# Summing the modulation products on VectorE, with the low parts of the feed-forward weights on GpSimd

## The chip, the core and the metric

One core of one Trainium2 chip runs the whole program. The metric is device microseconds of one execution: the median of three timed runs is 2607.32 us (2606.67 to 2611.72).

## The reference, cut to what matters

Two blocks in float32 over 256 tokens of x and 256 of a context (512 together, 1024 features). The vector c (and c_ctx for the context) gives, through one large product per layer, the shifts, scales and gates with which every norm and every residual addition is modulated. That product is what the change moves.

```python
def _modulation(s, w, b):
    m = s @ w + b
    return m.reshape(s.shape[0], N_MOD, 1, D_MODEL)

def _modulate(h, shift, scale):
    return _rms_norm(h) * (1.0 + scale) + shift

def _swiglu(h, w_in, w_out):
    g, u = jnp.split(h @ w_in, 2, axis=-1)
    return (jax.nn.silu(g) * u) @ w_out
...
    for layer in range(DEPTH):
        mod = _modulation(sc, ada_w[layer], ada_b[layer])
        modc = _modulation(scc, ada_w[layer], ada_b[layer])
        h = h + 0.5 * mod[:, 2] * _swiglu(_modulate(h, mod[:, 0], mod[:, 1]),
                                          ffn_w_in[layer, 0], ffn_w_out[layer, 0])
...
        mod_x = jnp.split((jax.nn.silu(c) @ w_mod[l] + b_mod[l])[:, None, :], N_MOD_2, axis=-1)
```

There are 9 sections of 1024 outputs in each of two layers and 6 in the second block: 24 sections. In order the program is: feed-forward, even mixer (a gated scan and a spatial gate), feed-forward, feed-forward, odd mixer (window attention), a feed-forward on x alone, then the second block (a mixer of attention and a state-space scan, and a gated convolution feed-forward). The first three feed-forwards run on all 512 tokens; they are called the wide ones here.

## The kernel before, in words

Python code composes a list of steps (`compose`), and each engine's function for a step issues its instructions in the order of that list; each engine works in order, and waits for semaphores of the others. Nothing else reorders the work.

*Weights.* Every large matrix is read once, in chunks of up to 128 x 2048 float32 (1 MB), by SP's DMA queue into four raw slots taken in turn (`load_ahead`, L240). A chunk of a product is split into a high part by ACT (`split_hi`, L1801) and a low part, the raw value minus the high part, by DVE (`split_lo`, L2000) or, where `low_on_pool` is set, by POOL (L2428). The two parts lie in one of three split slots; up to four chunks are prepared ahead (`prepare_ahead`, L295). The raw slot is free once the low part is made. `project` (L453) then multiplies: three products (high by high, low by high, high by low) of 128x128 by 128x512 for each pair of tiles, all under L1472.

*Feed-forward* (`hidden`, L561). 22 inward steps, each one chunk: 48 products give gate and up banks; ACT and DVE make silu(gate) times up (L1839, L2037) and split it (L1844, L2042). After 11 or 12 of them come four pairs of outward steps (36 and 30 products), whose results DVE adds to h with a gate (`add_gated`, L1988). The first two inward chunks go together, so 20 single inward steps and 8 outward pairs make a wide feed-forward.

*Modulation.* A section's weights (1024 x 1024) are four chunks of 1 MB, 96 in all, that share the four raw slots but are not split. `side_step` (L328) takes one chunk: PE multiplies it by silu(c) in 16 small products (`mod_rows`, out 32x256), ACT copies the rows out (L1806), PE turns them at the next side step (two transposes, L1481, `mod_turn`), and DVE sums the groups and adds the bias (L2005, L2007). Side steps stand ahead of every inward and outward product of a wide feed-forward until no section is left, and beside the scan of the even mixer. 8 chunks run at the start (`first_ffn`), 28, 14 and 24 in the three wide feed-forwards, 22 beside the scan. `finish_side` (L354) runs what is left after a feed-forward.

```python
        def inward(j):
            found = {}
            self.side_step()
            self.project(w_in[0], w_in[1] + j, KD, 2 * P, n, lambda k: self.n_parts(k, n), ready,
                         lambda t, bank, m: found.__setitem__(t, (bank, m)))
            gated(j, found)
```

Of the kernel before, what the change touches and what calls it, by code (L numbers as in the profile page):

```python
# [16 lines left out]
P = 128  # L17
# [169 lines left out]
class Plan:  # L187


    def __init__(self, mem, dram, order):  # L190
# [14 lines left out]
        self.side, self.side_open = [], None  # L205
# [21 lines left out]
    def interleave(self, items, every=1, side=0, beside=iter(())):  # L227
        items, active = iter(items), []
        for n in count():
# [7 lines left out]
            self.side_step(side)  # L237
# [87 lines left out]
    def modulation(self, name, at, pair, dest, bias, sections):  # L325
        self.side += [(name, at, sec, q, pair, dest, bias) for sec in sections for q in range(D // 256)]

    def side_step(self, n=1):  # L328
        for _ in range(n):
            if not self.side:  # L330
                return
            name, first, sec, q, pair, dest, bias = self.side.pop(0)
            i, landed, raw, _ = self.next_chunk(name, first + sec * 4 + q, CHUNK, parts=False)
            bank, bank_freed = self.banks.take()
            row, row_freed = self.temps.take()
            self.add("mod_rows", i=i, landed=landed, w=raw.rearrange("p (k n) -> p k n", k=KD), pair=pair, bank=bank,
                     bank_freed=bank_freed, row=row, row_freed=row_freed)
            self.done_with(i, ("mod_rows", i))
            self.banks.give(bank, ("mod_row", i))
            self.end_side()  # L340
            at = sec * KD + 2 * q
            self.side_open = (i, row, dest[:, at:at + 2, :], self.vec(bias[0], bias[1] + at, 2))

    def end_side(self):
        if self.side_open is None:
            return
        i, row, out, bias = self.side_open
        self.side_open = None
        bank, freed = self.banks.take()
        self.add("mod_turn", i=i, row=row, bank=bank, freed=freed, out=out, bias=bias)  # L350
        self.temps.give(row, ("mod_turned", i))
        self.banks.give(bank, ("mod_sum", i))

    def finish_side(self):  # L354
        while self.side:
            self.side_step()
        self.end_side()
# [90 lines left out]
    def mod_scale(self, dest, sec):  # L448
        return lambda k, s: dest[:, sec * KD + k, s:s + 1]
# [111 lines left out]
    def hidden(self, w_in, w_out, n, ready, gate, finish, found=None):  # L561
# [19 lines left out]
        def outward(half):  # L581
            tiles = list(range(half * (KF // 2), (half + 1) * (KF // 2)))
            parts = [tiles[0:6], tiles[6:11]]
            for q in range(D // 256):
                banks = None
                for i, part in enumerate(parts):
                    self.side_step()
# [5 lines left out]
                                         first=i == 0, last=i == 1, banks=banks)  # L593
            for j in tiles:
                self.a_free[placed[j][0]] = ("product", len(self.asked) - 1, 1)

        half = KF // 2
        if found is None:
            self.side_step()
# [13 lines left out]
        outward(1)  # L613

    def first_ffn(self, dest):
        n, per = TOK, D // 256
        self.split_ahead = 1
        ready, found = [], [{}, {}]
        norm = self.norm_steps(self.mod_scale(dest, 1), self.mod_scale(dest, 0), n, ready, True)
# [3 lines left out]
        def scale_shift(q):  # L623
            self.side = [("ada", 0, sec, q, 0, dest, ("ada_b", 0)) for sec in (1, 0)]
            self.finish_side()
# [13 lines left out]
        self.modulation("ada", 0, 0, dest, ("ada_b", 0), [2, 3, 4, 5, 6, 7, 8])  # L639
        halved = []  # L640

        def finish(k, bank, m, final):
            if not halved:
                halved.append(True)
# [2030 lines left out]
```

## Time and profile before

| what | value |
|---|---|
| median of 3 runs | 2607.32 us (2606.67 to 2611.72) |
| profiled execution, its own time | 2606.33 us |
| its span in the trace | 2604.5 us |
| PE, DVE, ACT, POOL busy | 94%, 45%, 38%, 9% |
| chain of waits by engine | PE 86%, DVE 7%, ACT 4%, issue 3% |
| modulation products on PE (x1536) | 105.8 us busy, 396 ns each, pipelined four at a time |
| low parts on DVE (x205), on POOL (x46) | 411.5 us, 179.9 us |
| mean HBM traffic | 128 GB/s |

Busy times overlap between engines, and the matmuls of PE overlap each other: the time that a group of products takes is read from the start of its first to the start of the next group. The chain of waits is followed back from the last instruction, so an engine's share of it is time that ended something. The profiled execution is 1.0 us under the median.

### The profile page before, as it was taken

How to read it: one execution, taken by the hardware profiler on the slowest of the kernel's cores; microseconds unless marked ns; L12 is line 12 of the kernel's file. 1: busy time of each engine (PE TensorE's matmuls, PEld its weight loads, DVE VectorE, ACT ScalarE, POOL GpSimd, SP SyncE). 2: the span in 40 equal slices, each digit the busy share in tenths (PEclk: the TensorE clock that was granted, in tenths of full speed). 3: DMA queues.
4: the chain of work that ended last, by engine and by line, in shares of the span. 5: the costliest groups of instructions: out<-in, count | busy, mean ns of one | idle time of the engine just before them, and what ended most of it. 6: DMA issues, size and time to landing. Idle time of an engine off the chain costs nothing.

```text
span 2604.5 us, 35355 instructions
## 1 busy us (share of the span) xinstructions
PE 2459.0 (94%) x14874; PEld 2003.8 (77%) x14874; DVE 1161.2 (45%) x1954; ACT 983.0 (38%) x1545; POOL 227.5 (9%) x82
## 2 busy tenths in 40 slices
PE   7999999999889999999999999989989978988997
PEld 4777777887657778877777877479978856777997
DVE  3322334345654233334323335835554486633664
ACT  4222223334333222223212223644444644654543
POOL 0000000001000000000000003020003562123000
PEclk8999999999989999999999999989999988998998
DMA  7445443224424442224445232025542201113452
GB/s 272 179 163 202 184 152 107 97 80 170 153 101 158 177 170 101 69 87 167 167 181 202 107 114 100 23 98 172 187 143 102 84 1 50 49 50 112 160 195 84
DMA packets 53072, 336.62 MB, mean 129 GB/s; under 512 B 5681, under 2 KB 7729, under 8 KB 21041
## 3 DMA queue, kind: packets, MB, share of 16 engines
q1 hardware_dynamic: 52912, 334.35, 35.8%
q8 instruction: 118, 1.93, 0.3%
q14 instruction: 42, 0.34, 0.0%
HBM read 333.28 MB, written 1.05 MB: 128 GB/s over the span
## 4 chain that ended last, share of the span: by engine, by line
PE 86%; DVE 7%; ACT 4%; issue 3%; DMA 0%; DVEq 0%; SPq 0%; POOL 0%; ACTq 0%
PE bank L1472 84%; PE bank L1481 2%; DVE temp L1988 1%; DVE column L2261 1%; ACT w_hi L1801 1%; DVE w_lo L2000 0%; DMA h<-tokens 0%; DVE temp L2277 0%; DVE l_q L2252 0%; DVE h L1988 0%; DVE temp L2248 0%; ACT y_hi L1844 0%; DVE e_short L2219 0%; ACT temp L1819 0%; DVE temp L2376 0%
## 5 line engine op out<-in xcount | busy, mean ns | idle before, releaser
L1472 PE MATMUL bank<-n_hi,w_hi 128*128 128x512 f32 (+1 forms) x2312 | 819.7, 355 | 30.5 <-DVE w_lo L2000 11.1
L1472 PE MATMUL bank<-n_hi,w_lo 128*128 128x512 f32 (+1 forms) x2312 | 808.9, 350 | 0.0
L1472 PE MATMUL bank<-n_lo,w_hi 128*128 128x512 f32 (+1 forms) x2312 | 808.6, 350 | 0.0
L2000 DVE TENSOR_TENSOR w_lo<-raw,w_hi 128x2048 fp32r<-128x2048 f32 (+3 forms) x205 | 411.5, 2010 | 659.6 <-ACT w_hi L1801 659.5
L1801 ACT ACTIVATE w_hi<-raw 128x2048 fp32r<-128x2048 f32 (+3 forms) x251 | 419.8, 1675 | 571.3 <-DMA raw<-ffn_in 253.6
L1472 PEld LDWEIGHTS bank<-n_hi,w_hi 128*128 128x128 f32 x2312 | 445.1, 193 | 93.7 <-issue 22.1
L1472 PEld LDWEIGHTS bank<-n_hi,w_lo 128*128 128x128 f32 x2312 | 444.3, 192 | 56.1
L1472 PEld LDWEIGHTS bank<-n_lo,w_hi 128*128 128x128 f32 x2312 | 445.4, 193 | 52.4
L2428 POOL TENSOR_TENSOR w_lo<-raw,w_hi 128x2048 fp32r<-128x2048 f32 (+2 forms) x46 | 179.9, 3913 | 2114.2 <-ACT w_hi L1801 2114.2
L1472 PE MATMUL bank<-a_hi,w_hi 128*128 128x512 f32 (+1 forms) x880 | 308.2, 350 | 0.0
L1472 PE MATMUL bank<-a_hi,w_lo 128*128 128x512 f32 (+1 forms) x880 | 305.3, 347 | 0.0
L1472 PE MATMUL bank<-a_lo,w_hi 128*128 128x512 f32 (+1 forms) x880 | 305.1, 347 | 0.0
L1472 PEld LDWEIGHTS bank<-a_hi,w_hi 128*128 128x128 f32 x880 | 166.6, 189 | 26.6 <-issue 6.7
L1472 PEld LDWEIGHTS bank<-a_hi,w_lo 128*128 128x128 f32 x880 | 166.6, 189 | 21.1
L1472 PEld LDWEIGHTS bank<-a_lo,w_hi 128*128 128x128 f32 x880 | 166.8, 189 | 19.9
L1844 ACT ACTIVATE a_hi<-temp 128x512 fp32r<-128x512 f32 (+1 forms) x110 | 60.1, 546 | 301.9 <-DVE temp L2037 276.1
L2037 DVE TENSOR_TENSOR temp<-temp,bank 128x512 f32<-128x512 f32 (+1 forms) x88 | 54.4, 618 | 179.8 <-PE bank L1472 174.9
L1481 PEld LDWEIGHTS bank<-matrices,temp 128*128 128x128 f32 (+1 forms) x456 | 50.4, 144 | 81.8 <-issue 42.5
L1472 PE MATMUL bank<-raw,silu_c 128*32 128x256 f32 x1536 | 105.8, 396 | 6.4 <-DMA raw<-ada 3.5
L1481 PE MATMUL bank<-matrices,temp 128*128 128x128 f32 (+1 forms) x456 | 84.0, 294 | 23.1 <-DVE temp L2277 15.5
L1988 DVE SCALAR_TENSOR_TENSOR h<-bank,mod,h 128x256 f32<-128x256 f32 x152 | 66.0, 479 | 77.6 <-PE bank L1472 77.5
L2042 DVE TENSOR_TENSOR a_lo<-temp,a_hi 128x512 fp32r<-128x512 f32 (+1 forms) x110 | 64.4, 586 | 75.0 <-ACT a_hi L1844 75.0
(334 smaller groups left out, 2450.0 us busy)
## 6 DMA issues: line engine op xcount, KB each, us to landing
raw<-ffn_in SPq DMA_DIRECT2D x88, 1024.0 KB, 6.9
raw<-ada SPq DMA_DIRECT2D x72, 1024.0 KB, 4.9
raw<-ffn_out SPq DMA_DIRECT2D x32, 768.0 KB, 5.0
raw<-mod SPq DMA_DIRECT2D x24, 1024.0 KB, 4.9
raw<-up SPq DMA_DIRECT2D x22, 1024.0 KB, 4.8
raw<-ffn_out SPq DMA_DIRECT2D x32, 640.0 KB, 4.3
raw<-even_in SPq DMA_DIRECT2D x12, 1024.0 KB, 4.9
raw<-mix_out SPq DMA_DIRECT2D x8, 1024.0 KB, 4.7
```

The source lines that it names most:

```text
L1472: return pe.e.matmul(out, lhs, rhs, start=start, stop=stop, skip_group_check=True)
L1481: return pe.e.transpose(out, x, ident[0:x.shape[0], 0:x.shape[0]])
L1801: run(out, raw, ACT.Copy).then_inc(*up("w_hi", i))
L1844: run(hi, t, ACT.Copy).then_inc(*up("part_hi", id))
L1988: return stt_(out=out, in0=a, scalar=scalar, in1=b, op0=op0, op1=op1)
L2000: tt_(out, raw, hi.bitcast(F32), ALU.subtract).then_inc(*up("w_lo", i))
L2037: tt_(t, t, u, ALU.mult).then_inc(*up("gated", id))
L2042: tt_(lo, t, hi.bitcast(F32), ALU.subtract).then_inc(*up("part_lo", id))
L2261: dve.e.tensor_reduce(top, bank[:, :], AX.X, ALU.max).then_inc(*up("soft_max"))
L2428: tt_(out, raw, hi.bitcast(F32), ALU.subtract).then_inc(*up("w_lo_pool", i))
```

## The change

The first two sections (8 chunks, `rows_now`) stay on PE as they were. The other 22 sections (88 chunks) are laid out anew on the host: a chunk now holds four of the eight row tiles of one half (512 columns) of a section. For each chunk DVE multiplies the raw weights by silu(c), a value per partition, and adds them up (`mod_part`): two accumulators of 128x512 (one for c, one for c_ctx), eight operations a chunk. After a section's four chunks PE sums four accumulators over the partitions with a block of ones (`mod_total`), ACT copies the 128x512 result, PE turns it (four transposes), and DVE adds the bias. The total comes three side steps after the last chunk, the turn one later; there are eight accumulators, so two sections can be open.

A side step now stands after the product of each of the 20 single inward steps, and after the first product of each outward pair: 28 chunks per wide feed-forward, in all three. None stand beside the scan. The four chunks that are left run in `finish_side` after the third one. In the wide feed-forwards `low_on_pool` is set, and POOL makes the low parts.

```diff
     def side_step(self, n=1):
         for _ in range(n):
+            self.move_sections()
             if not self.side:
                 return
...
+            if half == 0:
+                self.opened[b] = ([self.accs.take() for _ in range(2)], i)
+            self.add("mod_part", i=i, before=before, landed=landed, w=raw.rearrange("p (k n) -> p k n", k=4),
+                     c=[[self.mem["silu_c"][:, pair, 4 * half + k, s:s + 1] for s in range(2)] for k in range(4)],
+                     accs=self.opened[b][0])
+            self.done_with(i, ("mod_part", i, 3, 1))
...
+    def move_sections(self, every=False):
+        for x in list(self.sections):
+            x["age"] += 1
+            if x["age"] == 3 or every and x["age"] < 3:
...
+                self.add("mod_total", id=x["id"], bank=bank, freed=freed, accs=x["accs"], row=x["row"], row_freed=row_freed)
...
+            if x["age"] == 4 or every:
...
+                self.add("mod_turn", i=x["id"], row=x["row"], bank=bank, freed=freed, out=x["out"], bias=x["bias"], many=4)
...
     def finish_side(self):
         while self.side:
             self.side_step()
-        self.end_side()
+        self.move_sections(True)
...
         def inward(j):
             found = {}
-            self.side_step()
             self.project(w_in[0], w_in[1] + j, KD, 2 * P, n, lambda k: self.n_parts(k, n), ready,
                          lambda t, bank, m: found.__setitem__(t, (bank, m)))
+            self.side_step()
             gated(j, found)
...
                 for i, part in enumerate(parts):
-                    self.side_step()
...
+                    if i == 0:
+                        self.side_step()
+                    else:
+                        self.move_sections()
...
+        self.low_on_pool = n == TOK
...
         outward(1)
+        self.low_on_pool = False
...
+    def mod_total(id, bank, freed, accs, **_):
+        pe.wait_ge(*at("mod_part", id, 3, 1))
+        pe.wait_ge(*at(*freed))
+        for g, (acc, _) in enumerate(accs):
+            m = mm(bank[32 * g:32 * g + 32, :], ones[:, 0:32], acc[:, :], True, True)
+        m.then_inc(*up("mod_total", id))
...
+    def mod_part(i, before, landed, w, c, accs):
+        dve.wait_ge(*at(*landed))
...
+        for k in range(4):
+            for s, (acc, _) in enumerate(accs):
+                if before is None and k == 0:
+                    m = ts_(acc[:, :], w[:, k, :], c[k][s], None, ALU.mult)
+                else:
+                    dve.wait_ge(*(at("mod_part", i, k - 1, s) if k else at("mod_part", before, 3, s)))
+                    m = stt(acc[:, :], w[:, k, :], c[k][s], acc[:, :], ALU.mult, ALU.add)
+                m.then_inc(*up("mod_part", i, k, s))
```

The scan's `interleave` loses its side steps, and its working tiles lie where the accumulators lie, so they wait for the last total before it. The other differences are names and bookkeeping.

**DVE, one inward step of the third feed-forward.** Names: `raw` a raw slot, `w_hi` and `w_lo` a split slot, `acc` an accumulator, `temp` silu(gate), `bank` PSUM. Before:

```order
L2000 TENSOR_TENSOR w_lo2_77<-raw1_69,w_hi2_74 128x2048
L2037 TENSOR_TENSOR temp1_85<-temp1_85,bank2 128x512
L2042 TENSOR_TENSOR a_lo_67<-temp1_85,a_hi_66 128x512
L2005 TENSOR_REDUCE mod_2_95<-bank0 128x4
L2007 TENSOR_TENSOR mod_2_95<-mod_2_95,vectors_91 128x4
```

The change, at the same place (of the eight operations of a chunk the third pair, like the second and the fourth, is left out):

```order
L2063 TENSOR_SCALAR acc2_92<-raw2_70,silu_c_104 128x512
L2063 TENSOR_SCALAR acc3_93<-raw2_70,silu_c_104 128x512
L2040 SCALAR_TENSOR_TENSOR acc2_92<-raw2_70,silu_c_104,acc2_92 128x512
L2040 SCALAR_TENSOR_TENSOR acc3_93<-raw2_70,silu_c_104,acc3_93 128x512
...
L2040 SCALAR_TENSOR_TENSOR acc2_92<-raw2_70,silu_c_104,acc2_92 128x512
L2040 SCALAR_TENSOR_TENSOR acc3_93<-raw2_70,silu_c_104,acc3_93 128x512
L2110 TENSOR_TENSOR temp0_84<-temp0_84,bank4 128x512
L2115 TENSOR_TENSOR a_lo_67<-temp0_84,a_hi_66 128x512
L2073 TENSOR_TENSOR mod1_102<-bank6,vectors_99 128x16
```

The reduction, its bias and the low part are gone from each step; eight operations on a whole raw chunk stand there, ahead of the multiply of silu, and once in four steps the bias of a whole section (`mod1` from `bank6`).

**DVE, from the last addition to h of the third feed-forward to the odd mixer's norm.** Before, with one modulation chunk's end in between:

```order
L1988 SCALAR_TENSOR_TENSOR h_63<-bank5,mod1_94,h_63 128x256 x2
L2005 TENSOR_REDUCE mod_2_95<-bank2 128x4
L2007 TENSOR_TENSOR mod_2_95<-mod_2_95,vectors_91 128x4
L2016 RECIPROCAL column4_102<-column4_102 128x4
L1988 SCALAR_TENSOR_TENSOR temp5_89<-h_63,mod1_94,bank3 128x256 x2
L1988 SCALAR_TENSOR_TENSOR temp0_84<-h_63,mod1_94,bank3 128x256 x2
L1988 SCALAR_TENSOR_TENSOR n_lo_65<-temp5_89,mod1_94,n_hi_64 128x256 x2
```

The change, of whose four chunks the first (`raw3`), the end of the second (`raw0`) and of the third (`raw1`) are shown:

```order
L2040 SCALAR_TENSOR_TENSOR h_63<-bank2,mod1_102,h_63 128x256 x2
L2063 TENSOR_SCALAR acc4_94<-raw3_71,silu_c_104 128x512
...
L2040 SCALAR_TENSOR_TENSOR acc5_95<-raw3_71,silu_c_104,acc5_95 128x512
L2052 TENSOR_TENSOR w_lo0_75<-raw3_71,w_hi0_72 128x2048
L2063 TENSOR_SCALAR acc6_96<-raw0_68,silu_c_104 128x512
...
L2052 TENSOR_TENSOR w_lo1_76<-raw0_68,w_hi1_73 128x2048
L2040 SCALAR_TENSOR_TENSOR acc4_94<-raw1_69,silu_c_104,acc4_94 128x512
...
L2040 SCALAR_TENSOR_TENSOR acc5_95<-raw1_69,silu_c_104,acc5_95 128x512
L2052 TENSOR_TENSOR w_lo2_77<-raw1_69,w_hi2_74 128x2048
L2040 SCALAR_TENSOR_TENSOR acc6_96<-raw2_70,silu_c_104,acc6_96 128x512
...
L2073 TENSOR_TENSOR mod_2_103<-bank3,vectors_99 128x16
L2089 RECIPROCAL column4_110<-column4_110 128x4
```

Four chunks' sums now stand ahead of the norm's RECIPROCAL, and between them three low parts of the odd mixer's chunks, each from the raw slot that the sum before it used.

**SP's loads at that place.** The change:

```order
L1483 DMA raw3_71<-mod_2 128x2048
L1483 DMA raw0_68<-mod_2 128x2048
L1483 DMA raw1_69<-mod_2 128x2048
L1483 DMA raw2_70<-mod_2 128x2048
L1483 DMA raw3_71<-odd_kv 128x2048
L1483 DMA raw0_68<-odd_kv 128x2048
L1483 DMA raw1_69<-odd_q 128x2048
```

The loads of the odd mixer's first three chunks come behind the four modulation chunks, into the slots of the first three of these; before, they came straight behind the feed-forward's last chunks.

## Rows read from the trace of the kernel before

**Rows 1.** Page: span, PE's line of part 1, part 4's shares by engine.
```profile
span 2604.5 us, 35355 instructions
...
PE 2459.0 (94%) x14874; PEld 2003.8 (77%) x14874; DVE 1161.2 (45%) x1954; ACT 983.0 (38%) x1545; POOL 227.5 (9%) x82
...
PE 86%; DVE 7%; ACT 4%; issue 3%; DMA 0%; DVEq 0%; SPq 0%; POOL 0%; ACTq 0%
```

**Rows 2.** Busy time by stretch: length, then each engine's us and instructions, PEclk, DMA share, GB/s.
```profile
892.30:904.60 12.30, 12.30 (x69) 9.52 (x68) 2.89 (x4) 3.10 (x4) 0.00 (x0) 1.00 0.47 171
991.92:1100.72 108.80, 108.80 (x482) 90.09 (x480) 34.89 (x30) 28.78 (x29) 0.00 (x0) 1.00 0.25 86
187.59:205.38 17.79, 17.79 (x104) 13.41 (x103) 3.27 (x7) 3.78 (x6) 0.00 (x0) 1.00 0.55 200
574.00:731.00 157.00, 143.51 (x1231) 112.76 (x1230) 94.99 (x232) 58.48 (x144) 16.50 (x6) 0.99 0.47 168
```

**Rows 3.** Timeline of PE, a modulation step between inward products: start, length, line, operation.
```profile
891.01 1.07 PE L1472 MATMUL bank<-raw,silu_c 128*32 128x256 f32 x16
892.01 0.44 PE L1481 MATMUL bank<-matrices,temp 128*128 128x128 f32 x2
892.20 0.48 PE L1472 MATMUL bank<-n_hi,w_hi 128*128 128x512 f32 x1
```

**Rows 4.** Chain of waits, 574 to 731 us (beside the scan): shares by line.
```profile
by line: PE bank L1472 69.7%; issue 6.1%; PE bank L1481 4.4%; DVE e_short L2219 3.6%; DVE w_plain L2162 1.9%; DVE n_lo L2042 1.6%; DVE e_short L2172 1.4%; DVE e_short L2217 1.2%; ACT e_short L1908 1.1%; DVE e_vb L2224 1.1%; DVE temp L2162 1
```

**Rows 5.** Timeline of PE, sums of squares between outward products.
```profile
410.51 1.05 PE L1472 MATMUL bank<-temp,matrices 128*32 128x512 f32 x4
411.49 0.50 PE L1472 MATMUL bank<-a_hi,w_hi 128*128 128x512 f32 x1
```

**Rows 6.** Groups by line and form: count, busy us, mean ns, idle before, releasers.
```profile
L1988 DVE SCALAR_TENSOR_TENSOR n_lo<-temp,mod,n_hi 128x256 fp32r<-128x256 f32 x112 | 49.1, 482 | 1.0 <-ACT n_hi L1829 1.0
L1988 DVE SCALAR_TENSOR_TENSOR h<-bank,mod,h 128x256 f32<-128x256 f32 x152 | 66.0, 479 | 77.6 <-PE bank L1472 77.5
L1988 DVE SCALAR_TENSOR_TENSOR temp<-bank,vectors,temp 128x510 f32<-128x510 f32 x36 | 26.9, 748 | 12.0 <-ACT temp L1856 11.0
L2037 DVE TENSOR_TENSOR temp<-temp,bank 128x512 f32<-128x512 f32 x66 | 45.1, 684 | 130.3 <-PE bank L1472 130.3
L2042 DVE TENSOR_TENSOR a_lo<-temp,a_hi 128x512 fp32r<-128x512 f32 x66 | 45.7, 692 | 50.7 <-ACT a_hi L1844 50.7
L2000 DVE TENSOR_TENSOR w_lo<-raw,w_hi 128x2048 fp32r<-128x2048 f32 x121 | 277.0, 2290 | 410.2 <-ACT w_hi L1801 410.1
L2428 POOL TENSOR_TENSOR w_lo<-raw,w_hi 128x2048 fp32r<-128x2048 f32 x31 | 142.8, 4611 | 1691.6 <-ACT w_hi L1801 1691.6
L1801 ACT ACTIVATE w_hi<-raw 128x2048 fp32r<-128x2048 f32 x152 | 289.6, 1907 | 322.3 <-DMA raw<-ffn_in 253.6 <-PE bank L1472 65.4 <-DMA raw<-even_in 3.2
L1839 ACT ACTIVATE temp<-bank 128x512 f32<-128x512 f32 x66 | 38.5, 583 | 60.9 <-PE bank L1472 60.8
```

**Rows 7.** Timelines of DVE (three) and POOL (last), odd mixer.
```profile
1593.28 0.43 DVE L2252 TENSOR_TENSOR o_k<-temp 128x256 f32<-128x256 f32 x1
1593.62 0.42 DVE L2247 TENSOR_TENSOR temp<-bank,stage 128x256 f32<-128x256 f32 x1
1594.48 4.88 DVE L2252 TENSOR_TENSOR o_k<-temp 128x256 f32<-128x256 f32 x1
1594.45 4.62 POOL L2428 TENSOR_TENSOR w_lo<-raw,w_hi 128x2048 fp32r<-128x2048 f32 x1 [3.22 <-ACT w_hi L1801]
```

**Rows 8.** Answer on DMA issues: count, KB each, median us from issue to landing.
```profile
raw<-mod SPq DMA_DIRECT2D x24, 1024.0 KB, 4.9
```

**Rows 9.** Timelines of DVE (first) and PE, third feed-forward into the odd mixer.
```profile
1566.43 0.88 DVE L1988 SCALAR_TENSOR_TENSOR h<-bank,mod,h 128x256 f32<-128x256 f32 x2 [1.71 <-PE bank L1472]
1567.67 1.46 PE L1472 MATMUL bank<-temp,matrices 128*32 128x512 f32 x4
1575.28 0.76 PE L1472 MATMUL bank<-n_hi,w_hi 128*128 128x512 f32 x1 [2.69 <-DVE n_lo L1988]
```

More of the change, by code:

```diff
@@ L204, in __init__ @@
         self.a_free, self.a_next = [START] * A_SLOTS, 0
-        self.side, self.side_open = [], None
+        self.accs = Buffers(mem["accs"])
+        self.side, self.sections, self.opened, self.there = [], [], {}, set()
         self.squares = []
@@ L321, in return_split, with modulation, need @@
             self.split_free.append((s, freed))
-    def modulation(self, name, at, pair, dest, bias, sections):
-        self.side += [(name, at, sec, q, pair, dest, bias) for sec in sections for q in range(D // 256)]
+    def modulation(self, name, at, pair, dest, bias, sections, ones, halves):
+        self.side += [(name, (at + sec) * 4 + 2 * half + b, b, half, sec, pair, dest, bias, ones, halves)
+                      for sec in sections for half in range(2) for b in range(2)]
+    def need(self, dest, sec):
+        while (dest.name, sec) not in self.there:
+            if self.side:
+                self.side_step()
+            else:
+                self.move_sections(True)
@@ L328, in side_step @@
     def side_step(self, n=1):
         for _ in range(n):
+            self.move_sections()
             if not self.side:
                 return
[L332 to L337, printed above, removed]
@@ L338, in side_step @@
-            self.done_with(i, ("mod_rows", i))
-            self.banks.give(bank, ("mod_row", i))
-            self.end_side()
[L341 to L352, printed above, removed]
+            name, at, b, half, sec, pair, dest, bias, ones, halves = self.side.pop(0)
@@ new lines, in side_step @@
+            i, landed, raw, _ = self.next_chunk(name, at, CHUNK, parts=False)
+            before = None if half == 0 else self.opened[b][1]
+            if half == 0:
[3 more added lines that the diff above has]
+                     accs=self.opened[b][0])
@@ L356, in finish_side, with rows_now, turn_rows @@
             self.side_step()
-        self.end_side()
+        self.move_sections(True)
+    def rows_now(self, at, dest, sec, q):
+        i, landed, raw, _ = self.next_chunk("ada_first", sec * 4 + q, CHUNK, parts=False)
+        bank, bank_freed = self.banks.take()
+        row, row_freed = self.temps.take()
+        self.add("mod_rows", i=i, landed=landed, w=raw.rearrange("p (k n) -> p k n", k=KD), pair=0, bank=bank,
+                 bank_freed=bank_freed, row=row, row_freed=row_freed)
+        self.done_with(i, ("mod_rows", i))
+        self.banks.give(bank, ("mod_row", i))
+        at = sec * KD + 2 * q
+        return i, row, dest[:, at:at + 2, :], self.vec("ada_b", at, 2)
+    def turn_rows(self, i, row, out, bias):
+        bank, freed = self.banks.take()
+        self.add("mod_turn", i=i, row=row, bank=bank, freed=freed, out=out, bias=bias, many=2)
+        self.temps.give(row, ("mod_turned", i))
+        self.banks.give(bank, ("mod_sum", i))
     def section(self, dest, sec, op, value):
@@ L885, in item @@
             tiles.give(r, ("scan_h",) + e)
-        self.interleave([item(d, step) for step in range(TT) for d in range(2)], 2, 1, beside)
+        self.interleave([item(d, step) for step in range(TT) for d in range(2)], 2, beside)
+        self.accs.free = [(b, ("scan_h", 1, TT - 1)) for b, _ in self.accs.free]
         for tile, _ in lent:
@@ L1538, in mod_rows, with mod_turn @@
         m.then_inc(*up("mod_rows", i))
-    def mod_turn(i, row, bank, freed, **_):
+    def mod_total(id, bank, freed, accs, **_):
[4 more added lines that the diff above has]
+        m.then_inc(*up("mod_total", id))
+    def mod_turn(i, row, bank, freed, many, **_):
         pe.wait_ge(*at("mod_row", i))
         pe.wait_ge(*at(*freed))
-        for j in range(2):
+        for j in range(many):
             m = turn(bank[:, j * P:(j + 1) * P], row[:, j * P:(j + 1) * P])
@@ L1806, in mod_rows, with mod_total @@
         run(row[:, 0:256], bank[:, 0:256], ACT.Copy).then_inc(*up("mod_row", i))
+    def mod_total(id, bank, row, row_freed, **_):
+        act.wait_ge(*at("mod_total", id))
+        act.wait_ge(*at(*row_freed))
+        run(row[:, :], bank[:, :], ACT.Copy).then_inc(*up("mod_row", id))
     def square(id, out, source, ready, freed, first):
```

95 lines of the change are left out of this document (62 added, 33 removed).

## The prediction

> **What bounds the kernel now.** I read the page first: PE is busy for 2459.0 of 2604.5 us and is 86% of the chain of waits, while DVE is busy 45% and POOL 9% [rows 1]. So wherever PE is the chain, work taken off PE is time saved, and work put on DVE or POOL is free as long as nobody waits for it. Where that holds I read stage by stage, from stretches of the busy-time table and the timeline [rows 2, 3].
>
> In the wide feed-forwards PE never idles: an inward step with a modulation step takes 12.30 us, all busy, at granted clock 1.00. A stretch without modulation holds 480 products in 108.80 us, so 0.2267 us each, and the 48 of an inward chunk take 10.88 us. A modulation step there costs 12.30 - 10.88 = **1.42 us**: 1.00 from the first row product to the first turn, 0.19 for the two turns [rows 3], 0.23 in the breaks around them. A pair of outward steps agrees: 17.79 us, less 66 products of 0.2267 (14.96), is 2.83, two steps of 1.42 [rows 2].
>
> Beside the scan PE is not the only bound: 143.5 busy of 157.0 us, DVE 95.0, and 74% of the chain there is PE (69.7 + 4.4) [rows 2, 4].
>
> **What is removed.** All 96 modulation chunks run on PE before; 8 still do. Of the 88, 66 lie in the wide feed-forwards; the first ones of the second and third stand in a wait for the norm, where PE has nothing else. The other 64 save 64 x 1.42 = **90.9 us**. The 22 beside the scan save at most 22 x 1.19 = 26.2 (row products and turns), at least about nothing where DVE's small operations are the chain. PE's 74% would give 19, but the next engine is close behind; I take half of the maximum, **13 us**.
>
> **What is added on PE.** 22 sections each get four products of a sum with a block of ones, and four turns. Nearest row: the four 128x512 sums of squares, 0.98 us from start to the next product [rows 5]. Four turns cost twice 0.19, and the two places a break of 0.23 each: 1.82 us. For 21 sections that is **38.2 us** (bounds 30 and 45); the last section stands in the tail, below.
>
> **What is added on DVE.** Per chunk 8 operations of 128x512: six or eight multiply-adds with both tensors in SBUF, the other two a plain multiply. The trace has no such multiply-add at this size, 7 of 8 operations in the mean. The 510-element one from PSUM takes 748 ns; at 256 elements the multiply-add takes 482 with SBUF operands (n_lo) and 479 with one in PSUM (h) [rows 6], so I take the same price for it, no more for the plain multiply, and successive ones start about 0.08 before the former ends (0.43 us from 1593.28, next at 1593.62) [rows 7]. That is about 0.65 each, **5.1 us a chunk** (bounds 4.5 and 6.0).
> The Trainium skill, "Vector Engine (DVE) Microarchitecture Reference", section 7, says that this instruction with two SBUF sources that are not bf16 has half the throughput; the pair 482 and 479 speaks against it, and the last rival is what the rule would make of the time.
>
> **What moves to POOL, and the shared stall.** With 5.1 us a chunk, DVE could not also make the low parts (2290 ns) without being late, so in the wide feed-forwards POOL makes them, 4611 ns each [rows 6]. The catch is in the odd mixer: while POOL makes a low part (1594.45, 4.62 us), DVE's copy from SBUF, 0.43 us a moment before, takes 4.88 [rows 7]. So one excludes the other. An inward step then needs 4.61 (POOL) + 5.1 (sums) + 0.69 (a_lo) = 10.4 us of this exclusive use, against a PE period of 10.88 + 1.82/4 = 11.3. It fits, at 92%, but DVE works in order: behind a sum that waits for its chunk or for POOL stand silu's multiply and a_lo, and the next weight load stands behind the chunk whose slot the sum frees. I put 0.18 us on each of 60 inward steps, **11 us** (bounds 0, and 45 if the multiplies, 0.68, are serial with it too). I cost three edits at nothing. Outward pairs have 15 us of PE (66 products) for two shorter POOL low parts and one sum; without that cover each of the 24 would cost what its serial need is over 15. A low part comes 2.3 us later from POOL than from DVE; up to four chunks are prepared ahead, so this hides behind a product of 10.9, and shows at most where the first product of a stretch waits for its chunk, 2.3 each time. The modulation loads are as many and as large as before; 18 more of them stand in the second and third feed-forwards (14 and 24 become 28 and 28), where an inward step moves 171 GB/s at a DMA share of 0.47 with such a load in it [rows 2]; a load that came late would hold the sum and all DVE behind it, which is in the bound of 45.
>
> **The tail of the third feed-forward.** 20 inward steps and 8 pairs make 28 chunks per feed-forward, 84 in three; four are left, and they run after its last addition to h, before the odd mixer's norm. The order on DVE there is: sum, low part of the first odd chunk, sum, low part, sum, low part, sum. Each low part is made from the raw slot that the sum before it has just freed. So DVE waits in order for a load (4.9 us [rows 8]), the high part on ACT (1907 ns) and its own low part (2290) [rows 6]: 9.1 us, three times. From the last addition: 4 x 5.1 + 3 x 9.1 = 47.7 us. Then total (0.98), row copy (nearest a 128x512 activation from PSUM, 0.58 [rows 6]) and four turns (0.38) on PE's in-order queue, and behind them the last squares and the norm, which before took 7.6 us (1567.67 to 1575.28); before, all of it took 8.0 after the addition's end at 1567.3 [rows 9]. Added: 47.7 + 2.0 + 7.6 - 8.0 = **49 us** (bounds 44 if a sum takes 4.5 us and each of the three waits 0.9 less, 58 with sums of 6.0 and 1.7 us of hand-over at each wait). This is where the saving goes.
>
> **Sum.** The profiled execution took 2606.3 us, 1.0 under the median. 2606.3 - 90.9 - 13 + 38.2 + 11 + 49 = 2600.6; against the median, and rounded, **2602 us**, 5 us below. A difference of 0.2%, 5.2 us, is about what a measurement can tell from none, so my point lies on that edge.
>
> **Rivals.**
> *Exclusive use is the bound (slower).* If POOL's low part, the sum, a_lo and the multiply before it run strictly one after the other (4.61 + 5.1 + 0.69 + 0.68 = 11.1) and hand-overs and waits for the chunk add 0.9, an inward step takes 12.0 us, not 11.3. That is 0.7 x 60 = 42 instead of 11: **2633**. It decides from a serial need above 11.3. For: 92% is already spoken for, and the stall in rows 7 is total. Against: the multiply reads PSUM and need not wait.
> *The tail is hidden (faster).* If the odd chunks' loads or low parts don't stand between the sums, only 4 x 5.1 us are exposed and the tail costs 22 instead of 49: **2575**. For: DVE is nearly idle in the pairs before. Against: the order as written puts them there, with the same slots.
> *The scan gives all, the stalls nothing (faster).* PE's 26 us come off whole and POOL always fits in a gap: 13 + 11 less, **2578**.
> *Two SBUF operands at half speed (slower).* If each multiply-add takes two passes, a chunk takes 7 x 1.3 + 0.65 = 9.8 us and an inward step 4.61 + 9.8 + 0.69 = 15.1, 3.8 over the period: 228 instead of 11, and 4 x 4.7 = 19 more in the tail: **2838**. The pair of 482 and 479 leaves it little. (The Trainium skill's rule above would do this.)
>
> **How the numbers follow.** Forecast (2585 to 2620): 0.42. Exclusive use: 0.27. Tail hidden: 0.17. Scan whole and no stalls: 0.11. Half speed: 0.03. Of the forecast's own 0.42, some 0.19 lies below 2602.1, 0.15 between that and 2612.5, 0.08 above; with the rivals faster is 0.19 + 0.17 + 0.11 = 0.47, same 0.15 + 0.04 from mild exclusive use = 0.19, slower 0.08 + 0.23 + 0.03 = 0.34. The range 2570 to 2645 takes in both faster rivals and the slower one up to 0.9 us a step; left out are half speed and combinations.
>
> **What would show it.** Right: inward steps at 11.1 to 11.6 us by the start of their products; 22 totals on PE of about 1 us; sums on DVE near 0.65 us apart, stretched by 4 to 5 us where POOL runs; a PE gap of 45 to 60 us before the first odd product, with three DVE waits of about 7 us for ACT's high part in it; the scan 5 to 20 us shorter. Wrong: multiply-adds of over 1.1 us without POOL; inward steps of 12 us or more; a gap of under 30 us before the odd mixer.

## The result, and the profile after

The changed kernel takes 2632.52 us (median of 6 runs, 2620.44 to 2638.33) against 2607.04 (6 runs, 2605.89 to 2611.90): ratio 1.0093, 95% interval 1.0079 to 1.0107. It is slower by 25 us, where 2602 and most likely a little faster was forecast. The profiled execution's span is 2633.9 us, 29.4 above that of before; the sums below are made on the two profiles.

From the page of the changed kernel, the lines that answer to [rows 1]:

```profile
span 2633.9 us, 33087 instructions
...
PE 2398.7 (91%) x13554; PEld 1982.7 (75%) x13554; DVE 1633.6 (62%) x2394; ACT 966.0 (37%) x1479; POOL 690.4 (26%) x192
...
PE 63%; DVE 17%; DMA 6%; issue 5%; ACT 5%; POOL 1%; SPq 0%; DVEq 0%; ACTq 0%
```

PE is busy for 60.3 us less (2459.0 - 2398.7), as intended, yet its share of the chain of waits fell from 86% to 63%: DVE now ends 17% and loads 6%. Busy time by stage, before and after: the three wide feed-forwards (from their first product to their last), what lies between the first two (the even mixer and its norms), the wait ahead of the odd mixer's first product, and the rest. Columns as in [rows 2].

```profile
34.50:442.10 407.60, 407.33 (x2166) 314.63 (x2165) 136.68 (x206) 110.42 (x136) 0.00 (x0) 1.00 0.46 172
442.10:782.90 340.80, 311.79 (x2158) 253.24 (x2156) 172.72 (x359) 130.99 (x244) 16.50 (x6) 0.96 0.34 119
782.90:1162.30 379.40, 379.37 (x1823) 303.63 (x1824) 132.35 (x166) 105.05 (x119) 0.00 (x0) 1.00 0.37 131
1172.00:1565.60 393.60, 393.60 (x2004) 308.77 (x2005) 133.94 (x184) 108.24 (x129) 0.00 (x0) 1.00 0.42 155
1565.60:1575.30 9.70, 5.76 (x31) 2.93 (x29) 4.00 (x12) 3.20 (x7) 0.00 (x0) 0.91 0.37 150
1575.30:2604.50 1029.20, 937.98 (x6550) 809.93 (x6550) 567.49 (x994) 507.01 (x878) 210.75 (x72) 0.95 0.29 100
```

```profile
34.20:429.60 395.40, 385.03 (x1736) 306.78 (x1735) 287.98 (x347) 104.83 (x114) 154.63 (x37) 0.98 0.45 170
429.60:759.10 329.50, 289.14 (x1757) 245.75 (x1755) 165.85 (x314) 123.75 (x223) 17.70 (x7) 0.93 0.18 66
759.10:1146.20 387.10, 378.01 (x1661) 302.98 (x1662) 283.32 (x333) 103.59 (x111) 160.28 (x38) 0.99 0.42 157
1156.60:1546.30 389.70, 380.25 (x1674) 304.12 (x1675) 285.75 (x334) 100.41 (x110) 150.55 (x36) 0.98 0.42 159
1546.30:1608.90 62.60, 12.16 (x53) 5.88 (x51) 31.11 (x48) 10.12 (x12) 0.00 (x0) 0.54 0.33 126
1608.90:2633.90 1025.00, 933.40 (x6550) 806.46 (x6550) 566.81 (x992) 505.34 (x877) 206.23 (x71) 0.95 0.29 100
```

| stage | before | after | difference | forecast |
|---|---|---|---|---|
| three wide feed-forwards | 1180.6 | 1172.2 | -8.4 | -90.9 + 38.2 + 11 = -41.7 |
| even mixer between the first two | 340.8 | 329.5 | -11.3 | -13 |
| wait ahead of the odd mixer | 9.7 | 62.6 | +52.9 | +49 |
| rest (start, second norm, all behind) | 1073.4 | 1069.6 | -3.8 | 0 |

So the tail and the mixer came as worked out. The feed-forwards did not: they lost 33 us more than forecast. There PE now stands idle, which before it did for 0.3 us in all: in the second, 378.01 of 387.10 us are busy, and the granted clock is 0.98 to 0.99 where it was 1.00.

**One of the stalls.** The chain of waits of the changed kernel ahead of the second pair of outward products in the first feed-forward's second half; PE works on the first pair from 359.9 to 375.1 meanwhile (start, length, what; L1510 are products, L1519 the turn, L2040 and L2063 the sum, L1847 high parts, L2501 low parts on POOL):

```profile
359.66 0.45 PE bank L1519 x4
...
360.14 0.18 DVE mod L2073
360.31 6.73 DVE acc L2040 x7
...
367.56 0.75 DVE acc L2040
...
368.32 4.62 DMA raw<-ffn_out
...
372.96 1.50 ACT w_hi L1847
...
374.53 3.89 POOL w_lo L2501
...
378.46 13.55 PE bank L1510 x49
```

In DVE's timeline, a sum while POOL does nothing:

```profile
106.60 5.38 DVE L2040 SCALAR_TENSOR_TENSOR acc<-raw,silu_c,acc 128x512 f32<-128x512 f32 x8
```

(POOL's next low part starts at 115.71, after 14.29 us of idle time:)

```profile
115.71 4.57 POOL L2501 TENSOR_TENSOR w_lo<-raw,w_hi 128x2048 fp32r<-128x2048 f32 x1 [14.29 <-ACT w_hi L1847]
```

The sum of that chain:

```profile
360.23 8.07 DVE L2040 SCALAR_TENSOR_TENSOR acc<-raw,silu_c,acc 128x512 f32<-128x512 f32 x8
```

And POOL beside it:

```profile
361.47 2.97 POOL L2501 TENSOR_TENSOR w_lo<-raw,w_hi 128x1280 fp32r<-128x1280 f32 x1 [3.64 <-ACT w_hi L1847]
```

Eight multiply-adds take 5.38 us when POOL does nothing and 8.07 when it makes a low part beside them. The section's bias (L2073) holds DVE until PE has turned; then the sum begins, meets POOL, ends at 368.3, and only then its raw slot is free for the load of an outward chunk, which needs 4.6 us, a high part and a low part on POOL that is itself drawn out to 3.9 (3.5 in experiment 2, where the sums are short). PE waits 3.35 us for it (375.11 to 378.46). Each of the six outward halves has one such gap (1.09 to 3.68 us, 15.4 in all), behind a sum of 7.6 to 8.6 us; in the first halves that sum stands behind a drawn-out a_lo and not behind the bias. Then PE's granted clock falls, to 0.57 over the 5 us from 380, most of them at the lower of its two levels (1.2 of 2.4 GHz); products that came every 0.23 us before come every 0.43 us there, and every 0.23 again from 385 on:

```profile
370.00:375.00 5.00, 5.00 (x23) 3.91 (x21) 5.00 (x9) 1.49 (x1) 0.47 (x1) 1.00 0.87 349
...
380.00:385.00 5.00, 5.00 (x15) 3.90 (x14) 5.00 (x5) 4.28 (x6) 4.03 (x2) 0.57 0.55 218
385.00:390.00 5.00, 5.00 (x25) 3.67 (x27) 3.99 (x2) 0.00 (x0) 3.44 (x1) 1.00 0.01 1
```

**The tail.** The chain of waits of the changed kernel from the last addition to h to PE's total:

```profile
1547.54 0.47 DVE h L2040
1548.01 0.79 DVE acc L2063 x2
1548.80 3.98 DVE acc L2040 x6
...
1552.80 4.64 DMA raw<-odd_kv
...
1557.46 1.92 ACT w_hi L1847
...
1559.40 2.29 DVE w_lo L2052
...
1575.65 5.31 DVE acc L2040 x8
...
1580.98 4.75 DMA raw<-odd_q
...
1585.75 1.92 ACT w_hi L1847
...
1587.69 2.29 DVE w_lo L2052
1589.98 5.31 DVE acc L2040 x8
...
1595.34 1.98 PE bank L1510 x8
```

Sum, load, high part, low part, three times (the second round is left out), then the last sum: 47.8 us from 1547.5 to 1595.3, where 47.7 was worked out. The first odd product starts at 1608.9.

### The profile page after: what moved, and what is told of

Read it like the earlier page. It is cut to its first block, busy times and chain, and to the rows that moved or that the text cites. A ratio compares the mean times of both kernels' runs of the same rounds, so it can differ in the third digit from the quotient of the medians.

```text
span 2633.9 us, 33087 instructions
## 1 busy us (share of the span) xinstructions
PE 2398.7 (91%) x13554; PEld 1982.7 (75%) x13554; DVE 1633.6 (62%) x2394; ACT 966.0 (37%) x1479; POOL 690.4 (26%) x192
## 4 chain that ended last, share of the span: by engine, by line
PE 63%; DVE 17%; DMA 6%; issue 5%; ACT 5%; POOL 1%; SPq 0%; DVEq 0%; ACTq 0%
PE bank L1510 62%; DVE acc L2040 8%; DMA raw<-ffn_in 4%; DMA raw<-ffn_out 2%; ACT w_hi L1847 1%; POOL w_lo L2501 1%; DVE temp L2040 1%; DVE a_lo L2115 1%; PE bank L1519 1%; DVE column L2334 1%; DVE w_lo L2052 1%; DVE temp L2110 0%; ACT a_hi L1895 0%; DVE h L2040 0%; DMA h<-tokens 0%
## 5 line engine op out<-in xcount | busy, mean ns | idle before, releaser
L2501 POOL TENSOR_TENSOR w_lo<-raw,w_hi 128x2048 fp32r<-128x2048 f32 (+4 forms) x156 | 642.8, 4124 | 1680.9 <-ACT w_hi L1847 1680.8
L1510 PE MATMUL bank<-n_hi,w_hi 128*128 128x512 f32 (+1 forms) x2312 | 820.6, 355 | 46.8 <-issue 14.4
L1510 PE MATMUL bank<-n_lo,w_hi 128*128 128x512 f32 (+1 forms) x2312 | 810.6, 351 | 0.0
L1510 PE MATMUL bank<-n_hi,w_lo 128*128 128x512 f32 (+1 forms) x2312 | 810.5, 351 | 0.0
L1847 ACT ACTIVATE w_hi<-raw 128x2048 fp32r<-128x2048 f32 (+3 forms) x251 | 420.0, 1676 | 597.1 <-DMA raw<-ffn_in 248.5
L2040 DVE SCALAR_TENSOR_TENSOR acc<-raw,silu_c,acc 128x512 f32<-128x512 f32 x616 | 609.6, 1058 | 0.2
L1510 PEld LDWEIGHTS bank<-n_hi,w_hi 128*128 128x128 f32 x2312 | 446.5, 193 | 124.1 <-issue 32.3
L1510 PEld LDWEIGHTS bank<-n_hi,w_lo 128*128 128x128 f32 x2312 | 445.5, 193 | 56.4
L1510 PEld LDWEIGHTS bank<-n_lo,w_hi 128*128 128x128 f32 x2312 | 446.5, 193 | 53.1
L1510 PE MATMUL bank<-a_hi,w_hi 128*128 128x512 f32 (+1 forms) x880 | 313.0, 356 | 15.4 <-POOL w_lo L2501 15.4
L1510 PE MATMUL bank<-a_lo,w_hi 128*128 128x512 f32 (+1 forms) x880 | 308.7, 351 | 0.0
L1510 PE MATMUL bank<-a_hi,w_lo 128*128 128x512 f32 (+1 forms) x880 | 308.6, 351 | 0.0
L2052 DVE TENSOR_TENSOR w_lo<-raw,w_hi 128x2048 fp32r<-128x2048 f32 (+2 forms) x95 | 191.3, 2019 | 123.2 <-ACT w_hi L1847 123.2
L1510 PEld LDWEIGHTS bank<-a_hi,w_hi 128*128 128x128 f32 x880 | 168.7, 192 | 50.2 <-POOL w_lo L2501 17.9
L1510 PEld LDWEIGHTS bank<-a_hi,w_lo 128*128 128x128 f32 x880 | 168.9, 192 | 22.1
L1510 PEld LDWEIGHTS bank<-a_lo,w_hi 128*128 128x128 f32 x880 | 169.2, 192 | 20.5
L2115 DVE TENSOR_TENSOR a_lo<-temp,a_hi 128x512 fp32r<-128x512 f32 (+1 forms) x110 | 130.0, 1182 | 75.1 <-ACT a_hi L1895 75.1
L2040 DVE SCALAR_TENSOR_TENSOR h<-bank,mod,h 128x256 f32<-128x256 f32 x152 | 66.3, 478 | 133.4 <-PE bank L1510 133.4
L2040 DVE SCALAR_TENSOR_TENSOR temp<-bank,vectors,temp 128x255 f32<-128x255 f32 (+3 forms) x108 | 66.9, 619 | 49.1 <-ACT temp L1914 27.1
L1510 PE MATMUL bank<-temp,matrices 128*32 128x512 f32 (+4 forms) x272 | 68.7, 548 | 23.7 <-ACT temp L1865 21.6
```

What stands on the lines that cost most here:

```text
L1510: return pe.e.matmul(out, lhs, rhs, start=start, stop=stop, skip_group_check=True)
L1847: run(out, raw, ACT.Copy).then_inc(*up("w_hi", i))
L2040: return stt_(out=out, in0=a, scalar=scalar, in1=b, op0=op0, op1=op1)
L2052: tt_(out, raw, hi.bitcast(F32), ALU.subtract).then_inc(*up("w_lo", i))
L2115: tt_(lo, t, hi.bitcast(F32), ALU.subtract).then_inc(*up("part_lo", id))
L2501: tt_(out, raw, hi.bitcast(F32), ALU.subtract).then_inc(*up("w_lo_pool", i))
```

## The experiments

All kernels below are edits of the changed one. Theory A: POOL's low part and DVE's multiply-adds from SBUF exclude each other, the sum holds its raw slot, the chunk loaded next is late. Rivals: the sums alone are too long (B), POOL's low part alone is too late (C), or the two lengths add on the loop of the raw slots without any exclusion (A2).

**1. Without the tail** (x1_no_tail).

```diff
         self.ffn(("ffn_in", 2 * KF), ("ffn_out", 32), mods[1], (0, 1, 2), TOK)
-        self.finish_side()
         self.low_on_pool = True
```

> The line that runs the last four modulation chunks between the third feed-forward and the odd mixer's norm is dropped; they then run in the fourth feed-forward, after its first four single inward products. Theory (the 62.6 us before the first odd product are the chain sum, load, high part, low part, three times): the gap falls to about 10 us and the time from 2632.5 by about 45 to 52 us, to 2580 to 2588. Rival (the odd mixer's own chunks are late whatever stands before them): the gap stays above 30 us and the time above 2600. Whether the four chunks cost anything in the fourth feed-forward: nothing by the theory, up to 5 us each if its loads are already the bound there.

Measured: 2592.43 us, 0.9945 of before (0.9924 to 0.9966), 40 under the change. The gap went from 62.6 to 10.6 us (first product at 1552.15, last of the feed-forward at 1541.6), so the chain was the tail. But from there to the last outward product of the second block's feed-forward it takes 1026.2 us against 1007.8. Of these 18, 15 lie where the four chunks now run, in the fourth feed-forward up to its first outward product (86.1 against 70.8 us): 3.8 us a chunk. The other 3 may not be theirs: the kernels that run no chunk there take 1010 to 1013 us for the whole stretch, and the change alone 1007.8. The 52 were right; "nothing" there was wrong. The chain of waits in those steps:

```profile
1757.55 0.76 DVE acc L2039
...
1758.32 4.93 DMA raw<-ffn_in
...
1763.27 1.92 ACT w_hi L1846
...
1765.21 2.29 DVE w_lo L2051
...
1767.51 4.04 DVE acc L2039 x7
```

It is the tail's chain once more. The low parts of this feed-forward are on DVE, behind the sums, so a sum, the load into the slot that it frees, the high part and the low part follow one another; from one sum's end to the next takes 14.5 us (1758.31 to 1772.82), and the 48 products of a chunk on 256 tokens, 6.0 us, do not cover it.

**2. Short sums** (x2_short_sums).

```diff
-                    m = stt(acc[:, :], w[:, k, :], c[k][s], acc[:, :], ALU.mult, ALU.add)
+                    m = stt(acc[:, 0:32], w[:, k, 0:32], c[k][s], acc[:, 0:32], ALU.mult, ALU.add)
```

> The change with every multiply-add of the sums on 32 of 512 columns (most of the modulation product is left out); the order, the loads, the low parts on POOL are as they are. Theory A (a sum that meets a low part on POOL takes 8 to 10 us instead of 5.4, holds its raw slot, and the weight chunk loaded into the next slot is late): the three wide feed-forwards fall from 1172 us by 35 to 50, since a sum is short and holds nothing; the tail keeps its three waits of 9.1 us and loses some 17 us of sums; in all 2565 to 2580. Theory B (the sums are too long for DVE's order by themselves): the same here. Theory C (the low part is late because POOL needs 4.7 us where DVE needed 2.3): the feed-forwards stay above 1160, the time above 2605.

Measured: 2574.84 us. The three feed-forwards (sum of the three stretches; its columns are length, then busy time of each engine):

```profile
sum 1126.90, PE 1125.42 PEld 906.16 DVE 463.18 ACT 311.42 POOL 444.54; mean PE 375.14 PEld 302.05 DVE 154.39 ACT 103.81 POOL 148.18
```

45 us less than 1172.2, with POOL's low parts at 4618 ns in the mean (4719 in the change, 4611 before it): C falls. The kernel leaves out most of the modulation product.

**3. Short low parts** (x3_short_low).

```diff
+            part = 256 if name == "w_lo_pool" and self.order[i][0] in ("ffn_in", "ffn_out") else width
-            self.add("split_lo_pool" if self.low_on_pool else "split_lo", i=i, out=self.mem["w_lo"][s][:, 0:width],
+            self.add("split_lo_pool" if self.low_on_pool else "split_lo", i=i, out=self.mem["w_lo"][s][:, 0:part],
```

> The change with the low parts that POOL makes in the wide feed-forwards on 256 columns only (the rest of a low part is left as it was, so part of the low products is wrong); all else as it is. Theory A: sums take 5.4 us everywhere, the three feed-forwards fall by 35 to 50 us, the time to 2582 to 2597. Theory C: the same. Theory B: no fall above 10 us, the time above 2622.

Measured: 2586.51 us, and for the feed-forwards:

```profile
sum 1124.80, PE 1123.32 PEld 904.57 DVE 613.52 ACT 312.42 POOL 113.55; mean PE 374.44 PEld 301.52 DVE 204.51 ACT 104.14 POOL 37.85
```

47 us less, with sums of full length: B falls. It takes both. The kernel leaves out most of each low part. This is also the price of the change's work on PE with no stall: 1180.6 - 1124.8 = 55.8 us saved, against 90.9 - 38.2 = 52.7 worked out.

**4. Low parts on DVE** (x4_low_on_dve).

```diff
-        self.low_on_pool = n == TOK
```

> The change with the low parts of the wide feed-forwards made by DVE, as before the change (the whole computation is done). Theories A and C: an inward step needs 2.3 + 5.4 + 0.7 + 0.7 = 9.1 us of DVE against 11.3 of PE, nothing excludes anything, and the feed-forwards fall by 30 to 50 us: 2583 to 2602. Theory B and what made me see a reason for the move to POOL (a low part that stands in DVE's order behind a sum that waits for its chunk, or holds it): DVE waits in order for loads, the feed-forwards grow by 20 us or much more, the time is over 2650.

Measured: 2902.78 us, 270 more than the change. The chain of waits in an inward step:

```profile
301.54 0.75 DVE acc L2039
...
302.68 6.95 DMA raw<-ffn_in
...
309.66 1.93 ACT w_hi L1846
...
311.61 2.29 DVE w_lo L2051
313.90 4.04 DVE acc L2039 x7
...
318.46 0.76 DVE acc L2039
```

Load, high part, low part and sum stand one behind the other in DVE's order, 16.9 us from one sum's last operation to the next one's (301.54 to 318.46), though DVE's own work is 9.1. I had put A and C on the wrong side here: nothing excludes anything in this version, but DVE waits in order for the load that its own last sum let start. It speaks for neither; it shows what the move to POOL avoids.

**5 and 6. Full sums that read PSUM, and their control** (x5_psum_operand, x5c_same_bank_kept). In both a free bank is taken from the plan for each chunk, and the totals are multiplied by zero, so that the modulation is its bias alone; in the first the bank is the second operand, and the addition is a comparison.

```diff
+            spare, spare_freed = self.banks.take()
+            self.banks.give(spare, ("mod_part", i, 3, 1))
...
-                    m = stt(acc[:, :], w[:, k, :], c[k][s], acc[:, :], ALU.mult, ALU.add)
+                    m = stt(acc[:, :], w[:, k, :], c[k][s], spare[:, :], ALU.mult, ALU.is_ge)
```

> The change with the second tensor of every multiply-add read from a free PSUM bank instead of the accumulator in SBUF (as many and as long operations, nothing else of their order; the sums are not formed, and the totals are multiplied by zero, so the modulation is its bias alone). Theory A1 (a multiply-add with two SBUF operands and POOL's low part exclude each other): such sums take about 5.4 us wherever POOL works, the three wide feed-forwards fall from 1172 us to 1125 to 1140, the time by 30 to 47 to 2585 to 2602. Theory A2 (no exclusion is needed: the sum's 5.4 and the low part's 4.7 us simply add on the way from one raw slot to the next): the feed-forwards stay within 10 us of 1172, the time above 2622.

> The control for the run before: the same PSUM bank is taken and given back, the totals are multiplied by zero in the same way, but the multiply-adds read their accumulator from SBUF as in the change. Both theories: as the change, 2632 within 8 us, feed-forwards 1172 within 8.

Measured: 2589.25 us and, for the control, 2625.71. The feed-forwards of the first, then of the control, summed as above:

```profile
sum 1130.00, PE 1127.17 PEld 906.45 DVE 628.53 ACT 311.39 POOL 444.06; mean PE 375.72 PEld 302.15 DVE 209.51 ACT 103.80 POOL 148.02
```

The control:

```profile
sum 1169.10, PE 1137.77 PEld 909.65 DVE 857.04 ACT 308.76 POOL 464.99; mean PE 379.26 PEld 303.22 DVE 285.68 ACT 102.92 POOL 155.00
```

and their multiply-adds (count, then shortest, median and longest in ns), first with PSUM:

```profile
L2043 DVE SCALAR_TENSOR_TENSOR acc<-raw,silu_c,bank x616: 729/740/750, 68.6 to 1552.6; 128x512 f32<-128x512 f32 x154
```

and in the control:

```profile
L2043 DVE SCALAR_TENSOR_TENSOR acc<-raw,silu_c,acc x616: 733/743/5104, 65.9 to 1582.4; 128x512 f32<-128x512 f32 x154
```

With one operand in PSUM none takes over 750 ns, beside the same work on POOL; with both in SBUF one takes up to 5104, about the length of a low part. The medians agree (740 and 743), so the comparison is no cheaper than the addition. The 39 us between 1130 and 1169 are the exclusion: A2 falls, A stands. This agrees with the Trainium skill, "GPSIMD Engine Reference", section 1, which names contention of the two engines for DVE instructions with two SBUF inputs. Here the longest of 616 is 5104 ns with two, and 750 with one.

The multiply-adds alone are freed by this. A sum's plain multiply from SBUF to SBUF still takes up to 3723 ns in experiment 5 (478 in the median), and a_lo 1162 in the mean (692 before the change).

**7 and 8. The four chunks after the norms; the sum ahead of the bias** (x6_four_in_norm, x7_sum_before_bias). First two more side steps in the second and third feed-forward, after their first two products; then the same with the open section moved after the sum.

```diff
             self.drain(self.first_inward(w_in, n, ready, found))
+            self.side_step()
         for j in range(2):
             gated(j, found[j])
+            if j == 0 and n == TOK and (w_in[1] > 0):
+                self.side_step()
...
-        self.finish_side()
+        self.move_sections(True)
```

```diff
         for _ in range(n):
-            self.move_sections()
             if not self.side:
+                self.move_sections()
                 return
...
+            self.move_sections()
```

> The whole computation, with the last four chunks at another place: two more side steps at the start of the second and of the third wide feed-forward, after their first two inward products, so that 28, 30 and 30 chunks run in the three and none stands before the odd mixer or in the fourth feed-forward. Theory (the 40 us that the first run gained are 52 of tail less 18 that the four chunks cost in the fourth feed-forward, whose steps are too short for another load): the time falls to 2568 to 2582. Rival (a chunk costs 4 to 5 us wherever it is put): 2588 to 2597.

> As the run before, but a side step adds its chunk's sum to the lists ahead of an open section's total and turn, so on DVE the section's bias (which waits for PE's turn behind a whole product) no longer stands ahead of the sum. Theory (in every fourth step this wait holds the sum and its raw slot by 3 to 5 us, and the late chunks come from there): 5 to 25 us less than the run before. Rival (the stalls come from POOL's exclusion wherever it falls): within 5 us of it.

Measured: 2602.39 us (2595.18 to 2612.49), then 2575.76. The first is a miss: the tail is gone (11.2 us) and nothing is paid behind it (1011.7), but the feed-forwards grew to 1181.3 (1168.5 in experiment 1) and the wait ahead of the third from 10.4 to 15.1 us. The second is 26.6 under it, just above the 5 to 25 expected, with 1163.5 in the feed-forwards: the open section, whose bias waits in DVE's order for PE's turn, did hold sums. The edit moves the section's total and turn on PE as well; what the bias alone is worth was not tried.

**9. The order alone** (x8_order_and_fourth): the edit of 8 on the kernel of 1.

> The first run (last four chunks in the fourth feed-forward) with the sum ahead of the open section's total, turn and bias; the whole computation. If that order is worth what it gained two runs ago (26 us, of which 18 lie in the three wide feed-forwards) wherever the four chunks stand: 2592 less 15 to 26, 2566 to 2577. If it only mended what the two side steps after the norm had broken: 2586 to 2594.

Measured: 2577.27 us, 15.2 under the first run, at the near end of what the order alone should give; feed-forwards 1151.3 against 1168.5. Yet its multiply-adds are held longer, not less (1113 ns in the mean against 1059), so the gain does not come from less waiting of the two engines for each other; it comes from where in DVE's order a sum stands.

**10 and 11. Sums in PSUM, done in full** (x9_psum_sums, x10_psum_and_fourth). The order of chunks is changed so that only one pair of accumulators is open; it takes two banks, and ACT copies it out before PE's total.

```diff
-                self.opened[b] = ([self.accs.take() for _ in range(2)], i)
+                self.opened[b] = ([self.banks.take() for _ in range(2)], i)
...
+    def mod_keep(i, banks, accs):
+        act.wait_ge(*at("mod_part", i, 3, 1))
+        for s, ((bank, _), (acc, freed)) in enumerate(zip(banks, accs)):
+            act.wait_ge(*at(*freed))
+            run(acc[:, :], bank[:, :], ACT.Copy).then_inc(*up("mod_keep", i, s))
```

> The run with the sum before the bias (28, 30 and 30 chunks), with the accumulators in PSUM: two banks are held for two chunks, the multiply-adds read raw from SBUF and the accumulator from PSUM, then ACT copies both into SBUF for PE's total; the whole computation. Theory (the stalls left in the feed-forwards, 1163 us against 1125 to 1130 without exclusion, come from POOL and DVE excluding each other): feed-forwards 1128 to 1142 and the time 2540 to 2556. Rival (two banks fewer for PE, or ACT's copies of 0.6 us, hold the products up): feed-forwards above 1155, time above 2568.

> The run before, with the last four chunks in the fourth feed-forward instead of after the norms of the second and third. If a chunk after a norm costs its 3 us PE gap and the waits behind it (the 15 us more that the feed-forwards and the wait ahead of one showed there), and a chunk in the fourth feed-forward 4.6 us: the two versions are within 10 us of each other, 2540 to 2562; if the cost after the norm was all exclusion, this one is 10 to 18 us slower than the run before.

Measured: **2545.97 us**, 0.9765 of before (0.9750 to 0.9781), and 2553.29, 0.9792 (0.9774 to 0.9810). The feed-forwards of the first:

```profile
sum 1127.90, PE 1126.35 PEld 906.56 DVE 645.16 ACT 356.27 POOL 453.18; mean PE 375.45 PEld 302.19 DVE 215.05 ACT 118.76 POOL 151.06
```

PE is idle for 1.6 of these 1127.9 us: no stall is left. The four chunks after the norms now cost the feed-forwards 0.9 us (1127.9 against 1127.0), where in 7 it was 12.8 over 1, so what they cost the feed-forwards there was exclusion. They still cost 5 us in the waits ahead of the third feed-forward and the odd mixer (10.9 and 14.5 us against 9.7 and 10.6). From the odd mixer on, the chunks in the fourth feed-forward cost 18 as in 1 (1028.7 against 1011.0), although no low part is on POOL there. The two times differ by 7.3 us, which by the expectation's own bounds would have spoken for a cost of the norm's gap; the stages say that both causes have a part. This version does the whole computation and is 60 us faster than the kernel before (2606.09 beside it), 87 faster than the change.

## Why the prediction was wrong

**Right in mechanism and size.** PE's saving less its totals (52.7 forecast, 55.8 in run 3). The price of a sum that meets nothing: 5.38 us with eight multiply-adds, 4.85 with six and two plain multiplies (1547.93 to 1552.78), where 5.1 was taken for both. A multiply-add of two SBUF operands has a median of 744 ns, and of 740 with one in PSUM (experiment 5). So the half throughput that the Trainium skill states ("Vector Engine (DVE) Microarchitecture Reference", section 7) is not seen at this size either. The mixer (13, measured 11.3). The tail (49, measured 52.9, by the very chain).

**The step that failed** is "It fits, at 92%", with "I put 0.18 us on each of 60 inward steps, 11 us", and the outward pairs among the "three edits at nothing". It is 47.4 us (1172.2 - 1124.8), above even the bound of 45 that stood beside the 11. By stretches of products against run 3, 20.8 lie in the inward ones (766.0 against 745.2), 0.35 a step, and 26.4 in the outward ones (406.2 against 379.8), 1.1 a pair. I treated the exclusion as a share of time; it acts on a delay (experiment 9: more waiting, less loss). A sum and a low part that meet are both late (sums of 8 us, low parts of 4719 ns in the mean, a_lo 1686 instead of 692), and both stand on the way from a freed raw slot to the next product: sum, load, high part, low part. Ahead of the gap of 2.95 us at 1450.26, between two inward products, it is a load of 8.30 us behind the sum, a high part of 1.93 and a low part of 4.57. An outward pair has time enough for its own work, but a chunk of the second pair is loaded into a slot that a sum at the turn from inward to outward steps frees. And a gap costs twice: PE idles for 28.9 us of the feed-forwards (1172.2 less 385.03, 378.01 and 380.25) against 1.5 in run 3 (1124.8 less 1123.32), 27 more; the other 20 are products at the lower granted clock after the gaps (means of 0.98, 0.99 and 0.98 over some 390 us each, where run 3 has 1.00).

**The rivals.** "Exclusive use is the bound" gave 2633, which is what was measured, but not by its mechanism: steps of 12.0 us throughout would show in the inward steps, and away from PE's gaps these are 10.9 to 12.0 us, as in run 3 (11.0 from 144.96 to 155.98); the rest lies at some ten gaps, and more than half of the loss in the outward pairs. That the sums agree is luck. Faster had 0.47, slower 0.34; the forecast leaned to the wrong side because it put a known total exclusion at a tenth of a step. What the profile of after was said to show of the rest (22 totals, most of 1.0 us, three waits of 6.6 to 6.7 us for ACT, a gap of 45 us on PE) it shows.

Not settled: which of the small differences in time makes the changed kernel's runs differ by 18 us among themselves, and how much of the 26.6 us of experiment 8 is the bias alone. Neither was tried.

## What to carry to other kernels

When two engines exclude each other, price the meeting on the loop that carries the buffer (who frees it, what is loaded next, who waits), not as a share of both engines' time; a share of 92% that "fits" cost four times what was allowed for it. A leftover that runs between two stages pays the whole chain of load and preparation once per buffer; put it where a product is long enough to cover that chain (in the fourth feed-forward it was not). Where an operand of each multiply-add can lie in PSUM instead of SBUF, that alone ends its exclusion: it was worth 36 us in the pair that differs in this only (2625.71 to 2589.25), and 30 in the whole computation, together with ACT's copies and another order of chunks (2575.76 to 2545.97).

## What the runs showed of the hardware

- DVE's multiply-add of two SBUF tensors took 744 ns in the median and up to 5135 beside a low part on POOL (SBUF to SBUF): one that began at 121.55, 0.23 us after a low part of 4.74 us, took 5.06 us. With one operand in PSUM it took 729 to 750 ns in 616 operations.
- POOL's low part of 128x2048 was late too: 4719 ns in the mean in the change, 4618 beside short sums.
- DVE's multiply of 128x512 by a value per partition took 480 ns into SBUF in the median and up to 3723 beside POOL (experiment 5); into PSUM 745 in the mean (experiment 10).
- Around a PE gap of 3.35 us (375.11 to 378.46) the granted clock was 1.00 from 370 to 375, 0.57 from 380 to 385, and 1.00 from 385 to 390; products came every 0.23 us before the gap, every 0.43 from 379.5 to 384, and every 0.23 again from 385 on.
